# Two head pairs of stick-breaking attention begin one projection unit earlier in a hybrid decoder trunk

**Profiler page.** One profiled execution on the slowest core, in us unless ns is written; L12 is line 12 of the kernel. 1 busy time (PEld: TensorE's weight loads), 2 busy tenths in 40 slices (PEclk: granted clock), 3 DMA queues, 4 the chain that ended last, 5 costly groups with the idle time before them and its releaser, 6 DMA issues.

```text
span 1585.5 us, 24104 instructions
## 1 busy us (share of the span) xinstructions
PE 1555.0 (98%) x9052; PEld 1358.9 (86%) x9052; DVE 1204.2 (76%) x1079; ACT 1003.0 (63%) x996; POOL 82.5 (5%) x82
## 2 busy tenths in 40 slices
PE   8999999999999999999999999999999999999998
PEld 7899999899998999999788888888878888788886
DVE  5596675554455597675788998989979899898996
ACT  5773545544444774645577776777767777677775
POOL 3012100000000112100000000000000000000000
PEclk9999999999999999999999999999999999999999
DMA  7334554454554234555479998999978999799993
GB/s 271 132 120 175 185 186 158 163 200 173 197 186 162 91 134 160 188 198 200 159 289 372 358 367 328 349 374 348 375 300 345 375 351 371 305 338 382 350 363 140
DMA packets 57247, 405.07 MB, mean 255 GB/s; under 512 B 6848, under 2 KB 6976, under 8 KB 8656
## 3 DMA queue, kind: packets, MB, share of 16 engines
q1 hardware_dynamic: 56016, 399.77, 67.1%
q0 software_dynamic: 1152, 4.26, 0.8%
HBM read 402.96 MB, written 1.05 MB: 255 GB/s over the span
## 4 chain that ended last, share of the span: by engine, by line
PE 91%; ACT 3%; DVE 3%; issue 1%; POOL 0%; DVEq 0%; ACTq 0%; POOLq 0%
PE ps L1581 28%; PE ps L1583 28%; PE ps L1582 28%; PE ps L2135 1%; PE ps L1852 1%; PE ps L1648 1%; DVE wlo L973 1%; ACT whi L880 0%; ACT whi L500 0%; DVE wlo L1482 0%; PE ps L1664 0%; PE ps L1768 0%; PE ps L2087 0%; PE ps L2088 0%; PE ps L1914 0%
## 5 line engine op out<-in xcount | busy, mean ns | idle before, releaser
L1482 DVE TENSOR_TENSOR wlo<-raw_e,whi 128x2048 fp32r<-128x2048 f32 x261 | 597.6, 2292 | 72.6 <-ACT whi L880 66.9
L880 ACT ACTIVATE whi<-raw_e 128x2048 fp32r<-128x2048 f32 x261 | 499.8, 1916 | 56.0 <-PE ps L1583 43.2
L973 DVE TENSOR_TENSOR wlo<-raw,whi 128x2048 fp32r<-128x2048 f32 x113 | 269.3, 2387 | 121.1 <-ACT whi L500 120.9
L500 ACT ACTIVATE whi<-raw 128x2048 fp32r<-128x2048 f32 x113 | 216.4, 1916 | 105.3 <-PE ps L1583 104.4
L1581 PE MATMUL ps<-whi,xn_r 128*128 128x512 f32 x696 | 278.9, 401 | 0.6 <-issue 0.6
L1583 PE MATMUL ps<-wlo,xn_r 128*128 128x512 f32 x696 | 272.4, 391 | 0.0
L1582 PE MATMUL ps<-whi,o_both 128*128 128x512 f32 x696 | 271.2, 390 | 0.0
L1581 PE MATMUL ps<-u_hi,whi 128*128 128x256 f32 x912 | 260.5, 286 | 0.5 <-DVE wlo L973 0.5
L1582 PE MATMUL ps<-u_hi,wlo 128*128 128x256 f32 x912 | 257.9, 283 | 0.0
L1583 PE MATMUL ps<-u_lo,whi 128*128 128x256 f32 x912 | 257.9, 283 | 0.0
L1581 PEld LDWEIGHTS ps<-u_hi,whi 128*128 128x128 f32 x912 | 174.7, 192 | 6.2 <-issue 3.5
(11 more groups left out here) (341 smaller groups left out, 2054.9 us busy)
## 6 DMA issues: line engine op xcount, KB each, us to landing
raw_e<-units SPq DMA_DIRECT2D x264, 1024.0 KB, 4.9
raw<-units SPq DMA_DIRECT2D x115, 1024.0 KB, 4.8
xtok<-mem POOLq DMA_DIRECT2D x2, 1024.0 KB, 5.5
xc<-gain_rows POOLq DMA_DIRECT2D x4, 512.0 KB, 6.7
h<-x SPq DMA_DIRECT2D x2, 512.0 KB, 3.9
out<-xn SPq DMA_DIRECT2D x1, 512.0 KB, 2.7
out<-xn SPq DMA_DIRECT2D x2, 256.0 KB, 2.6
wdt<-w_dt SPq DMA_DIRECT2D x1, 64.0 KB, 3.8
```

Source lines behind the costliest of these rows:

```text
L500: act.activation(whi[:, u % HL, :], raw_at(u), ACT.Copy).then_inc(hi_made, 1)
L880: act.activation(whi[:, (MOE0 + j) % HL, :], raw_e[:, (RAW + j) % RAW_E, :], ACT.Copy).then_inc(hi_made, 1)
L973: dve.tensor_tensor(out=wlo[:, u % HL, :], in0=raw_at(u), in1=whi[:, u % HL, :].bitcast(F32), op=ALU.subtract).then_inc(lo_made, 1)
L1482: dve.tensor_tensor(out=wlo[:, (MOE0 + j) % HL, :], in0=raw_e[:, (RAW + j) % RAW_E, :], in1=whi[:, (MOE0 + j) % HL, :].bitcast(F32), op=AL ...
```

**Old kernel.**

| what | value |
|---|---|
| time, median of 3 | 1587.09 us (1585.77 to 1587.41) |
| profiled execution: its own time, its span | 1587.21 us, 1585.5 us |
| TensorE busy | 1555.0 us, 98% of the span |
| VectorE busy, ScalarE busy, GpSimd busy | 1204.2 us, 1003.0 us, 82.5 us |
| granted TensorE clock, whole span | 0.998 |
| chain of work that ended last: TensorE, ScalarE, VectorE | 91%, 3%, 3% |
| one unit of q, k or xbc on TensorE | about 5.8 us |
| one split of a unit: ScalarE copy, VectorE subtraction | 1.9 us, 2.3 us |
| one group of scores on TensorE (start to start of what follows) | 0.86 us |

**Task.**

```python
# SEQ 256, D_MODEL 1024, DEPTH 2, SB_HEADS 8, SB_HEAD_DIM 64, SB_BLOCK 128
u = rmsnorm(h, norm_mix[i])
proj = u @ w_in[i]
z, xbc, dt_raw, qkv, g_ssd, g_sb = jnp.split(proj, offsets, axis=-1)
...
dt = jax.nn.softplus((dt_raw + dt_bias).astype(jnp.float32))
a = (dt * -jnp.exp(a_log.astype(jnp.float32))).reshape(Bsz, nc, L, G, hg)
...
zb = jnp.einsum('bhtd,bhsd->bhts', q[:, :, t0:t1], k[:, :, :t1]).astype(jnp.float32) * scale
log_keep = jnp.where(mask, jax.nn.log_sigmoid(-zb), 0.0)
log_between = lax.cumsum(log_keep, axis=3, reverse=True) - log_keep
att = jnp.where(mask, jnp.exp(jax.nn.log_sigmoid(zb) + log_between), 0.0)
outs.append(jnp.einsum('bhts,bhsd->bthd', att.astype(v.dtype), v[:, :, :t1]))
```

**Modification.** The units of q and k are ordered q0, k0, q1, k1, in the list of weights and in the programs of all engines. With q0 and k0 the first two head pairs are complete. TensorE runs q0, k0, q1, then `scores(0)` and `scores(1)`, then k1. ScalarE runs the copy of q1, `softplus_tail(0)`, a weight copy, `softplus_tail(1)`, and then the copy of k1. VectorE does `softplus(0)` ahead of the weight subtractions that stood before it. The small `dt` part keeps its place behind the second and third unit. No arithmetic is added or left out.

```diff
--- before.py
+++ after.py
@@ -63,7 +63,7 @@
 SPACE = 207 * 1024
 
 
-MIX = ([("q", j) for j in range(2)] + [("k", j) for j in range(2)] + [("v", j) for j in range(2)]
+MIX = ([(n, j) for j in range(2) for n in ("q", "k")] + [("v", j) for j in range(2)]
        + [("xbc", j) for j in (4, 0, 1, 2, 3)] + [("ga", j) for j in range(4)] + [("gb", j) for j in range(4)]
        + [("z", j) for j in range(4)] + [("sbo", j) for j in range(2)] + [("ssdo", j) for j in range(4)]
        + [("wout", j) for j in range(4)] + [("xk", j) for j in range(2)]
@@ -592,32 +592,6 @@
                     act.activation(wr_hi, wr_k, ACT.Copy).then_inc(wr_hi_made, 1)
                 act.activation(sdt[:, 4, 0, :], rowof(l, 1), ACT.Exp).then_inc(small_hi, 1)
 
-                for n, j in [("q", 0), ("q", 1), ("k", 0), ("k", 1)]:
-                    o = result(l, n, j)
-                    c = (0 if n == "q" else 4) + 2 * j
-                    act.activation(qk[:, c:c + 2, :], o.rearrange("p (a b) -> p a b", a=2), ACT.Copy,
-                                   scale=(HD ** -0.5 if n == "q" else 1.0)).then_inc(out_read_act, 1)
-                    if (n, j) == ("q", 1):
-
-                        feed(UNIT_OF[l, "k", 0] + 2)
-                        act.wait_ge(dt_sum, l + 1)
-                        link(act.activation(sdt[:, 1, :, :], sdt[:, 0, :, :], ACT.Abs))
-                        link(act.activation(sdt[:, 1, :, :], sdt[:, 1, :, :], ACT.Exp, scale=-1.0))
-                        act.activation(sdt[:, 1, :, :], sdt[:, 1, :, :], ACT.Ln, bias=1.0).then_inc(dt_ln, 1)
-                        act.wait_ge(dt_a, l + 1)
-                        if l:
-                            act.wait_ge(a_tri, 4 * l)
-                        act.activation(a_hi[:, :, :], sdt[:, 3, :, :], ACT.Copy).then_inc(a_hi_made, 1)
-                if l == 0:
-                    for t in range(NT):
-                        o = wide_result(l, "v", 0, t)
-                        act.activation(va[:, t, :], o, ACT.Copy).then_inc(out_read_act, 1)
-
-                act.wait_ge(dt_cum, l + 1)
-                act.activation(eacum[:, :, :], ps[:, 7, 64:96].rearrange("p (a b) -> p a b", a=2),
-                               ACT.Exp).then_inc(dt_exp, 1)
-
-
                 def softplus_tail(p):
                     z = ps[:, 2 + 2 * (p % 2):4 + 2 * (p % 2), 0:384]
                     act.wait_ge(sb_z, 4 * l + p + 1)
@@ -627,6 +601,38 @@
                     link(act.activation(sbl[:, :, :], sbl[:, :, :], ACT.Exp, scale=-1.0))
                     act.activation(sbl[:, :, :], sbl[:, :, :], ACT.Ln, bias=1.0).then_inc(sb_ln, 1)
 
+                def heads_out(n, j):
+                    o = result(l, n, j)
+                    c = (0 if n == "q" else 4) + 2 * j
+                    act.activation(qk[:, c:c + 2, :], o.rearrange("p (a b) -> p a b", a=2), ACT.Copy,
+                                   scale=(HD ** -0.5 if n == "q" else 1.0)).then_inc(out_read_act, 1)
+
+                heads_out("q", 0)
+                heads_out("k", 0)
+                feed(UNIT_OF[l, "q", 1] + 2)
+                act.wait_ge(dt_sum, l + 1)
+                link(act.activation(sdt[:, 1, :, :], sdt[:, 0, :, :], ACT.Abs))
+                link(act.activation(sdt[:, 1, :, :], sdt[:, 1, :, :], ACT.Exp, scale=-1.0))
+                act.activation(sdt[:, 1, :, :], sdt[:, 1, :, :], ACT.Ln, bias=1.0).then_inc(dt_ln, 1)
+                act.wait_ge(dt_a, l + 1)
+                if l:
+                    act.wait_ge(a_tri, 4 * l)
+                act.activation(a_hi[:, :, :], sdt[:, 3, :, :], ACT.Copy).then_inc(a_hi_made, 1)
+                heads_out("q", 1)
+                softplus_tail(0)
+                feed(UNIT_OF[l, "k", 1] + 2)
+                softplus_tail(1)
+                heads_out("k", 1)
+                if l == 0:
+                    for t in range(NT):
+                        o = wide_result(l, "v", 0, t)
+                        act.activation(va[:, t, :], o, ACT.Copy).then_inc(out_read_act, 1)
+
+                act.wait_ge(dt_cum, l + 1)
+                act.activation(eacum[:, :, :], ps[:, 7, 64:96].rearrange("p (a b) -> p a b", a=2),
+                               ACT.Exp).then_inc(dt_exp, 1)
+
+
                 def exp_att(p):
                     act.wait_ge(sb_lp, 4 * l + p + 1)
                     if 4 * l + p >= 1:
@@ -654,8 +660,6 @@
                     act.activation(xc[:, 2 * j:2 * j + 2, :], xc[:, 2 * j:2 * j + 2, :],
                                    ACT.Silu).then_inc(silued, 1)
 
-                softplus_tail(0)
-                softplus_tail(1)
                 exp_att(0)
                 pad(0)
                 exp_att(1)
@@ -1074,7 +1078,7 @@
                     dve.tensor_tensor(out=wr_lo, in0=wr_k, in1=wr_hi.bitcast(F32),
                                       op=ALU.subtract).then_inc(wr_lo_made, 1)
                     dve.wait_ge(params_in, 48)
-                feed(UNIT_OF[l, "q", 1] + 2)
+                feed(UNIT_OF[l, "k", 0] + 2)
                 dve.wait_ge(small_hi, 2 * l + 2)
 
                 dve.wait_ge(dt_ps, l + 1)
@@ -1142,8 +1146,9 @@
                         else:
                             ins.then_inc(conved, 1)
 
+                feed(UNIT_OF[l, "q", 1] + 2)
+                softplus(0)
                 feed(UNIT_OF[l, "k" if l else "v", 1] + 2)
-                softplus(0)
                 softplus(1)
                 mask_att(0)
                 conv(0)
@@ -1728,25 +1733,14 @@
                     ins = three(ps[0:HEADS, 7, 0:S], wdt_hi[:, c], wdt_lo[:, c], u_hi[:, k, :], u_lo[:, k, :],
                                 k == 0, k == KD - 1)
                 ins.then_inc(dtT_ps, 1)
-                by_feature(l, "q", 1, u_hi, u_lo)
+                by_feature(l, "k", 0, u_hi, u_lo)
                 pe.wait_ge(dtT_out, l + 1)
                 for t in range(NT):
                     ins = pe.transpose(ps[:, 7, HEADS * t:HEADS * t + HEADS], by_head[:, P * t:P * t + P],
                                        ident[0:HEADS, 0:HEADS])
                 ins.then_inc(dt_ps, 1)
-                for j in range(2):
-                    by_feature(l, "k", j, u_hi, u_lo)
-
-                pe.wait_ge(dt_a, l + 1)
-                pe.matmul(ps[:, 7, 64:80], tri_le[:, :], sdt[:, 3, 1, :], start=True, stop=True)
-                pe.matmul(ps[:, 7, 80:96], tri_gt[:, :], sdt[:, 3, 0, :], start=True, stop=True).then_inc(dt_cum, 1)
-                if l == 0:
-                    by_token_wide(l, "v", 0, u_hi, u_lo)
-
-
-
                 def scores(p):
-                    pe.wait_ge(out_read_act, out_reader(OUT_NO[l, "k", 1, 0])[1])
+                    pe.wait_ge(out_read_act, out_reader(OUT_NO[l, "k", p // 2, 0])[1])
                     if p >= 2:
                         pe.wait_ge(sb_exp, 4 * l + p - 1)
                     elif l == 0:
@@ -1789,8 +1783,15 @@
                                         skip_group_check=True)
                     ins.then_inc(sb_y, 1)
 
+                by_feature(l, "q", 1, u_hi, u_lo)
                 scores(0)
                 scores(1)
+                by_feature(l, "k", 1, u_hi, u_lo)
+                pe.wait_ge(dt_a, l + 1)
+                pe.matmul(ps[:, 7, 64:80], tri_le[:, :], sdt[:, 3, 1, :], start=True, stop=True)
+                pe.matmul(ps[:, 7, 80:96], tri_gt[:, :], sdt[:, 3, 0, :], start=True, stop=True).then_inc(dt_cum, 1)
+                if l == 0:
+                    by_token_wide(l, "v", 0, u_hi, u_lo)
                 by_feature(l, "xbc", 4, u_hi, u_lo)
                 log_between(0)
                 by_feature(l, "xbc", 0, u_hi, u_lo)
```

**Estimate beforehand.** The prediction took TensorE to bound the kernel and summed 1587.1 us - 2.45 (idle time regained) + 3.2 (new wait in layer 0) = 1587.9 us; it predicted 1587.8 us, range 1584.8 to 1590.0.

**Effect.** Run time stayed within half a per cent, up by 0.20%.

| | before | changed |
|---|---|---|
| median, 10 runs each | 1586.46 us (1585.16 to 1588.24) | 1589.40 us (1587.59 to 1592.25) |
| ratio, 95% interval | | 1.0020 (1.0011 to 1.0029) |
| span of the profiled execution | 1585.5 us | 1587.7 us |
| granted clock, whole span | 0.998 | 0.996 |

A forecast was written before the change was run, and what follows sets the result against it.

The forecast's parts named there:

- the bank of k1 stalls layer 0: Layer 0, second half of v: k1's copy frees its bank at 13.8 us after q1; TensorE needs it at 10.6.
- The size of the wait, 3.2 us: Layer 0: TensorE stands about 3.2 us for the bank that k1's copy frees, added to the time.
- VectorE's softplus 1.8 us in layer 0: Layer 0, between the two softplus tails: VectorE's softplus takes 1.8 us, so tail(1) starts at 8.1 us after q1.
- What comes back, 2.45 us: Attention of both layers: TensorE's idle time, 0.48 us in layer 0 and 1.97 in layer 1, nearly all regained.
- Layer 1: no stall: Layer 1: k1's copy ends at 14.9 us, before TensorE wants the bank at about 15.3; little slack.
- the forecast's 14.9 us: Layer 1: estimated end of k1's copy, counted from the end of q1, with softplus(0) stretched.
- the row that it names: Profile row cited for layer 1's stretched softplus(0): mask multiply beside GpSimd's products, 2.59 us.
- its own count of 13.8: Layer 0: end of k1's 0.6 us copy, counted from the end of q1, after tail(1) ends at 13.2 us.
- the 15.3: Layer 1: about when TensorE wants the bank of k1, since xbc4 and log_between(0) lie between.

**Why the prediction was right, and where its sizes were off.**

The forecast was 1587.8 us, in a range of 1584.8 to 1590.0, against 1587.09 before; the measured time is 1589.40, against a kernel before at 1586.46 beside it. It lies in the range, and what was forecast happened, a new wait in layer 0 larger than what came back, but the forecast added 0.7 us and the kernel 2.9. That it stayed in the range is partly luck: two terms on the side of the loss were short by 2.5 us together, and the gain was short by 1.1, which hid part of that.

**The main cause.** In layer 0 TensorE stands for 3.94 us after the first quarter of the v pair, since the PSUM bank that it needs is freed by ScalarE's copy of k1 (the second unit of k), and the change puts that copy behind two softplus tails on ScalarE, at 46.69 us where k1 was done at about 40. It then runs nine matmul steps in 3.61 us in place of 2.04, at a granted clock of 0.51. Against these 5.5 us (5.7 counted from start to start of the matmuls) stand 1.1 us won in layer 0 and 2.5 in layer 1. With that copy moved between the two tails and nothing else altered, the wait and the slow stretch are gone and the kernel takes 1583.28 us, 0.9981 (0.9972 to 0.9990) of the kernel before, where the changed one takes 1.0020 (1.0011 to 1.0029).

**That the bank of k1 stalls layer 0: right.** The forecast counted 3.2 us from both engines' orders: copy out at 13.8 us after the end of q1, TensorE there at 10.6. It came to 14.7 and 10.8. It was right too that both tails need both table loads: 1.28 us each, four ahead of the copy. So the tails were no shorter than in the kernel before (5.1 us each), and the copy didn't come in time.

**The size of the wait, 3.2 us: short by 0.7 (0.9 from start to start).** The forecast gave VectorE's softplus 1.8 us in layer 0, from a place where GpSimd was idle, and allowed for GpSimd only in layer 1. But its products run there too, from 31.92 to 41.02 us, and the mask multiply took 1.85 us and not 0.69. With these products held back it took 0.69 and the wait fell to 2.79 us. The trace of the kernel before had the row for it: GpSimd's first product starts at 31.79 us, right behind the `dt` part, which the change does not move.

**The clock behind the wait: left out, 1.57 us.** This was the largest miss. The forecast charged the idle time and no more. With sixteen matmuls that no result needs ahead of the wait, needed work resumed at the same moment but at 0.23 us a step in place of 0.43, and GpSimd's square root behind the attention came 1.4 us sooner. The Trainium skill, "TensorE: Matmul & The Clock Gate", section "What's actually happening", says that a gate passes all of a 2.4 GHz clock or half of it by how busy the array has been. The trace agrees: 0.51 behind the idle 3.94 us, 1.00 where that gap was filled.

**What comes back, 2.45 us: too small by 1.1.** The forecast took the idle time of the profile, 0.48 us in layer 0 and 1.97 in layer 1, for all that an earlier start can give back. All of it went, but behind both attentions GpSimd's square root shows 1.1 and 2.5 us. Idle time undercounts a wait: it begins at the modelled end of the matmul before, and the first matmul behind a wait also runs longer. In layer 1 the wait ahead of log_between(0) was 1.26 us of idle time, while its matmuls with the gap ahead of them took 3.31 us before and 1.79 in the changed kernel, 1.52 less. The same count over the attention of layer 0 gives 1.11 us, of which the forecast saw 0.48. About 0.3 us of layer 1's gain comes with the order of the units alone: with the scores and tails back in their old places the wait for the copy of the last k unit was gone all the same.

**Layer 1: no stall, right.** The copy of k1 ended at 540.52 us and the last matmul of log_between(0), ahead of the unit that needs the bank, started at about 541.1 us. The slack was about 0.6 us, thin, as forecast (0.4). But the forecast's 14.9 us for the end of that copy doesn't follow from the row that it names: with the mask multiply at 2.59 us in place of 0.69, its own count of 13.8 becomes 15.7, behind the 15.3 at which TensorE wants the bank, a stall of 0.4 us. The multiply took 1.86 us and the copy ended 14.6 us after q1, so the estimate came out and the row would not have.

The sum of layer 0 from the traces, start to start, is 4.10 + 1.57 - 1.11 = +4.56 us, against 4.78 - 0.14 = 4.64 by the square root behind the attention, once the two traces are aligned ahead of the tails; with -2.5 us of layer 1 it is about +2.1. The profiled spans differ by 2.2 and the medians by 2.9 us (interval 1.7 to 4.6); the rest of the median can't be told from scatter.

**What to carry to other kernels.**

When work is pulled forward on an engine that also frees buffers, look at what the moved work now stands in front of: the 0.6 us copy of k1, put behind 13 us of tails and waits, cost more (5.7 us) than the earlier tails gave back (3.6), and one line moved ahead of the second tail turned the change into a gain of 0.2%. Price a new wait like this one, 3.94 us on a busy TensorE, with the slow matmuls behind it too. Count what a wait costs from the start of one matmul to the start of the next, and not by its idle time alone. And take an engine's durations from a place where the same neighbours run.

**What the runs showed of the hardware.**

- VectorE's multiply with both operands in SBUF doesn't slow down beside GpSimd's product, it seems to wait for it: it ended 0.55 us behind GpSimd's instruction in three places (41.57 and 41.02 us; 534.82 and 534.26; before the change 536.41 and 535.86), where it takes 0.69 us alone. The instruction ahead of it, with one operand in PSUM, took 0.96 us either way. The Trainium skill, "GPSIMD Engine Reference", section "1. Specifications", names contention with VectorE instructions that have two SBUF inputs; these rows agree. It goes the other way too: GpSimd's first product took 5.53 us in layer 0 of the changed kernel, beside a VectorE subtraction with two SBUF operands that had begun 0.23 us before it (31.69 and 31.92 us), and the second, with no such subtraction beside it, 3.61.
- An idle time of 2.8 us was already followed by matmuls at half the clock (4.46 us for steps that take 2.72, at a granted clock of 0.57 from 46 to 50 us). Shorter waits in the kernel before were not: behind 1.26 us (536.47 us) and behind 2.00 us (1376.88 us, among the experts) the stretches show 1.00.
